# Retention chunks staggered on TensorE and VectorE, and the sample states' decay on GpSimd

**Profile.** How to read it: one execution, slowest core, us unless ns; L and a number is a source line. 1 busy time by engine, 2 the same in 40 slices (tenths; PEclk the granted TensorE clock), 3 DMA queues, 4 the chain that set the end, 5 groups by cost and what they waited for, 6 DMA issues and landing times. The chain is left out here.

```text
span 1487.3 us, 27099 instructions
## 1 busy us (share of the span) xinstructions
PE 1405.3 (94%) x10150; PEld 1216.6 (82%) x10150; DVE 556.1 (37%) x1102; ACT 417.2 (28%) x622; POOL 193.6 (13%) x309
## 2 busy tenths in 40 slices
PE   6999999999999999999997768999899999999995
PEld 6999999999987647777773445567699999999994
DVE  3332323322251338893112446452533333322224
ACT  4333333212241231100131001340734343322223
POOL 0000000033213102212113212102500000000011
PEclk9999999999999989999998978999999999999998
DMA  5222222233322328888365744501022222223221
GB/s 190 84 86 84 85 85 84 68 115 106 94 67 75 103 73 261 261 267 265 133 220 188 244 149 170 194 6 57 29 85 85 85 86 93 89 68 90 87 80 60
DMA packets 65352, 176.76 MB, mean 119 GB/s; under 512 B 9681, under 2 KB 13778, under 8 KB 65042
## 3 DMA queue, kind: packets, MB, share of 16 engines
q1 hardware_dynamic: 49874, 131.30, 27.1%
q0 software_dynamic: 14560, 40.96, 8.4%
q10 hardware_dynamic: 864, 3.80, 0.7%
HBM read 169.00 MB, written 7.02 MB: 118 GB/s over the span
## 5 line engine op out<-in xcount | busy, mean ns | idle before, releaser
L365 PE MATMUL ps<-x_high,w_high 128*128 128x280 f32 (+1 forms) x1408 | 413.9, 294 | 17.8 <-DVE x_low L1078 10.6
L365 PE MATMUL ps<-x_high,w_low 128*128 128x280 f32 (+1 forms) x1408 | 411.0, 292 | 0.0
L365 PE MATMUL ps<-x_low,w_high 128*128 128x280 f32 (+1 forms) x1408 | 410.9, 292 | 0.0
L1072 DVE TENSOR_TENSOR w_low<-wring,w_high 128x1024 fp32r<-128x1024 f32 (+1 forms) x136 | 163.0, 1199 | 508.5 <-ACT w_high L839 508.4
L365 PEld LDWEIGHTS ps<-x_high,w_high 128*128 128x128 f32 x1408 | 267.9, 190 | 22.8 <-issue 13.6
L365 PEld LDWEIGHTS ps<-x_low,w_high 128*128 128x128 f32 x1408 | 268.0, 190 | 0.0
L365 PEld LDWEIGHTS ps<-x_high,w_low 128*128 128x128 f32 x1408 | 267.4, 190 | 0.0
L365 PE MATMUL ps<-xbuf,wring 128*128 128x280 f32 x1056 | 262.6, 405 | 1.2 <-ACT aux L839 0.9
L839 ACT ACTIVATE w_high<-wring 128x1024 fp32r<-128x1024 f32 (+1 forms) x136 | 140.7, 1035 | 423.7 <-PE ps L365 422.7
L365 PEld LDWEIGHTS ps<-xbuf,wring 128*128 128x128 f32 x1056 | 197.5, 191 | 58.3 <-issue 9.2
L365 PE MATMUL ps<-h_high,w_low 128*128 128x280 f32 (+1 forms) x704 | 203.8, 289 | 0.0
(11 more groups left out here) (190 smaller groups left out, 1184.5 us busy)
## 6 DMA issues: line engine op xcount, KB each, us to landing
wring<-in_wg SPq DMA_DIRECT2D x44, 512.0 KB, 3.4
wring<-in_wu SPq DMA_DIRECT2D x44, 512.0 KB, 3.4
wring<-in_w_in SPq DMA_DIRECT2D x33, 512.0 KB, 4.1
wring<-in_wd SPq DMA_DIRECT2D x32, 512.0 KB, 3.5
dring<-in_k_pool POOLq DMA_DIRECT2D x64, 256.0 KB, 4.5
dring<-in_k_pool SPq DMA_DIRECT2D x64, 256.0 KB, 3.9
dring<-in_v_pool POOLq DMA_DIRECT2D x64, 256.0 KB, 4.3
dring<-in_v_pool SPq DMA_DIRECT2D x64, 256.0 KB, 3.9
```

Source lines behind the costliest of these rows:

```text
L365: return nc.tensor.matmul(out, lhs, rhs, start=start, stop=stop, **kw)
L1072: v.tensor_tensor(wl[:, to, 0:n], w4[:, s, 0:n], wh[:, to, 0:n].bitcast(F32), ALU.subtract) \
```

**Starting point.**

| | before |
|---|---|
| median of the runs | 1487.87 us |
| the profiled execution's own time | 1489.0 us |
| its span | 1487.3 us |
| mean granted clock of TensorE | 0.972 |
| PE busy | 1405.3 us (94%) |
| DVE busy | 556.1 us (37%) |
| ACT busy | 417.2 us (28%) |
| POOL busy | 193.6 us (13%) |
| HBM read, written | 169.00 MB, 7.02 MB |

**Task.**

```python
def _retention_chunk(q, k, v, s_prev, lg):
    ...
    inner = jnp.einsum('bnhd,bmhd->bhnm', q, k) * decay[None]
    intra = jnp.einsum('bhnm,bmhe->bnhe', inner, v)
    ...
    cross = jnp.einsum('bnhd,bhde->bnhe', q, sp) * xi[None, :, :, None]
    ...
    s_new = jnp.exp(L * lg)[None, :, None, None] * sp + jnp.einsum('bmhd,bmhe->bhde', k * zeta[None, :, :, None], v)
    return intra + cross, s_new

def _mixer_out(att, ret, g, w_out):
    ...
    mu = jnp.mean(ret, axis=-1, keepdims=True)
    var = jnp.mean(jnp.square(ret - mu), axis=-1, keepdims=True)
    retn = ((ret - mu) * lax.rsqrt(var + GN_EPS)).reshape(B, T, RET_WIDTH).astype(g.dtype)
    y = jnp.concatenate([att.reshape(B, T, ATT_WIDTH), jax.nn.silu(g) * retn], axis=-1)
    return y @ w_out
```

**Modification.** The prompt's loop is staggered on both engines. TensorE issues the next chunk's `ret_in` right behind this chunk's state, and `ret_out` of the chunk before behind that; one value page of eight moves behind the loop. VectorE scales the next chunk's scores and keys ahead of this chunk's statistics, and gates the chunk before between its statistics and its normalization, which are two functions now. Outputs alternate between PSUM banks 2 and 6. For the samples, the state's product with its decay goes from VectorE to GpSimd, for all eight states ahead of their stores.

```diff
             new_state(0, META, vrt)
+            ret_in(real(0), P)
             for t in TILES:
-                ret_in(real(t), P)
                 value_pages(1)
 ...
-                    o = ps[:, 2, hd * P:(hd + 1) * P]
+                    o = ps[:, 2 + 4 * (t % 2), hd * P:(hd + 1) * P]
 ...
                 new_state(t + 1, P, vr[:, t, :])
-                value_pages(1)
-                ret_out(t)
-                pe.wait_ge(sem("mixr_done"), t + 1)
+                if t < 3:
+                    ret_in(real(t + 1), P)
+                    value_pages(1)
+                if t:
+                    ret_out(t - 1)
+            ret_out(3)
+            pe.wait_ge(sem("mixr_done"), 4)
             ret_in(SMP, NS)
 ...
-            def group_norm(cn, n, o_ps):
+            def group_stats(n, o_ps):
                 for hd in range(RH):
                     v.bn_stats(bn[0:n, 6 * hd:6 * hd + 6], o_ps(hd)).then_inc(own.sem, 1)
                 dve.wait_ge(own.sem, own.up(4))
                 for hd in range(RH):
                     last = v.bn_aggr(bag[0:n, 2 * hd:2 * hd + 2], bn[0:n, 6 * hd:6 * hd + 6])
                 last.then_inc(sem("bag_done"), 1)
+
+            def group_norm(cn, n, o_ps):
                 dve.wait_ge(sem("bag_done"), cn + 1)
 ...
+            def chunk_scale(t):
+                ret_scale(t, real(t), P, h4(dec, P), (h4(qx_b, P), h4(xi, P)), c("zeta"))
+
+            chunk_scale(0)
             for t in TILES:
-                ret_scale(t, real(t), P, h4(dec, P), (h4(qx_b, P), h4(xi, P)), c("zeta"))
+                def out_ps(hd):
+                    return ps[:, 2 + 4 * (t % 2), hd * P:(hd + 1) * P]
+
 ...
                 v.tensor_tensor(sr, sr, ps[:, 3, :], ALU.add).then_inc(sem("sr_done"), 1)
-                group_norm(t, P, lambda hd: ps[:, 2, hd * P:(hd + 1) * P])
-                gated(t, real(t), P, 5)
+                if t < 3:
+                    chunk_scale(t + 1)
+                group_stats(P, out_ps)
+                if t:
+                    gated(t - 1, real(t - 1), P, 5)
+                group_norm(t, P, out_ps)
+            gated(3, real(3), P, 5)
 ...
                 o = st_ap(b)
-                seq(v.tensor_tensor(h4(o, P), h4(o, P), gam[:, 8:12].unsqueeze(2).broadcast_to([P, RH, P]), ALU.mult))
+                dve.wait_ge(sem("st_aged"), b + 1)
                 dve.wait_ge(sem("dst_full"), b + 1)
                 v.tensor_tensor(o, o, ps[:, 2 - b % 2, :], ALU.add).then_inc(sem("st_new"), 1)
 ...
+            for b in range(NB):
+                pool.wait_ge(sem("cross_full"), b + 1)
+                o = st_ap(b).rearrange("p (h m) -> p h m", h=RH)
+                pool.tensor_tensor(o, o, c("gam")[:, 8:12].unsqueeze(2).broadcast_to([P, RH, P]), ALU.mult) \
+                    .then_inc(sem("st_aged"), 1)
             for b in range(NB):
                 pool.wait_ge(sem("st_new"), b + 1)
                 pool.dma_start(rs_o[b], st_ap(b)).then_inc(sem("st_out"), 16)
```

More of the change, by code:

```diff
@@ L1361, in _, with cross_ps @@
                 o = st_ap(b)
-                seq(v.tensor_tensor(h4(o, P), h4(o, P), gam[:, 8:12].unsqueeze(2).broadcast_to([P, RH, P]), ALU.mult))
+                dve.wait_ge(sem("st_aged"), b + 1)
                 dve.wait_ge(sem("dst_full"), b + 1)
                 v.tensor_tensor(o, o, ps[:, 2 - b % 2, :], ALU.add).then_inc(sem("st_new"), 1)
-            group_norm(4, NS, lambda hd: ps[0:NS, (3, 4, 5, 6)[hd], 0:P])
+            def cross_ps(hd):
+                return ps[0:NS, (3, 4, 5, 6)[hd], 0:P]
+            group_stats(NS, cross_ps)
+            group_norm(4, NS, cross_ps)
             gated(4, SMP, NS, 0)
```

**Estimate beforehand.** The prediction took a chain passing between TensorE and VectorE as the chunks' bound. From 1487.9 us it took 19 for the stagger and added 1.1 (page), 1 (waiting) and 0.5 (GpSimd decay): 1471.5 us, 8 in 10 between 1468.5 and 1477.

**After the run.** New time over old: 0.9898, so faster.

| | before | after |
|---|---|---|
| median of the runs | 1486.48 us (17 runs) | 1470.36 us (17 runs) |
| the profiled execution's own time | 1489.0 us | 1469.71 us |
| its span | 1487.3 us | 1468.0 us |
| mean granted clock of TensorE | 0.972 | 0.979 |
| DVE busy | 556.1 us | 553.4 us |

The ratio of the times is 0.9898, with a 95% interval from 0.9883 to 0.9913: the changed kernel is faster by 1.0%, 16.1 us by the medians. The runs of before spread over 1484.05 to 1490.92 us and those of the changed kernel over 1468.58 to 1485.00, so single executions are compared by stretches of the trace and not by their spans.

A forecast was written before the change was run, and what follows sets the result against it.

The forecast's parts named there:

- The bound is a chain between two engines, and its tail leaves the loop: 55.4 to 36 us: Prompt's four chunks: a TensorE-VectorE chain sets the time; taking its tail out of the loop saves 19 us.
- The clock: Staggered chunk loop: TensorE's work counted at full clock, about 7 us a turn; no lower clock charged.
- the old chunk's tail, 6.6 us: Chunk loop before: from the state's decay at 852.91 to the next scores at 859.50, rows normalized, turned and gated.
- One page more behind the loop: 1.1 us: Behind the prompt's loop: one value page more stands there, adding 1.1 us.
- Turns of 7.7 us, and 1 us for late pages: Staggered chunk loop: each turn estimated at 7.7 us, with 1 us allowed for waiting on value pages.
- that waiting: Chunk loop: 1 us allowed for value pages, about 10 MB needing 34 of the loop's 36 us.
- The cap of 290 GB/s: Chunks' page and state transfers: rate of the stretch with the busiest queues, used to get 34 us.
- The decay of the samples' states on GpSimd brings nothing and costs 0.5 us: Samples' batches: TensorE busy 17.55 of 17.60 us, so no gain; last product ends later, stores wait: 0.5 us.
- The price: Samples' states: 0.5 us for GpSimd's decay, with a product of 128x560 taking it 1.36 us.
- the way to the other side: Chunks and batches: transfers keep chunks at 14 us, GpSimd products over 2.5 us stretch batches 4 us: 1492 us; slower: 0.02.

**Why the prediction was right, and where it missed.**

The prediction said 1471.5 us (1468.5 to 1477), 16.4 us less than the 1487.87 us known then; measured were 1470.36 us and 16.1 us less (ratio 0.9898, 0.9883 to 0.9913). The main cause is that the normalized rows' turn and gate no longer stand between one chunk's state and the next chunk's scores and output, which also leaves TensorE without long waits in the loop and so at its full clock. A turn of the loop went from 13.9-14.4 us to 7.4-9.2, the four chunks from 55.45 to 37.61 us. With the stagger alone, the samples' states aged on VectorE as before, the kernel took 1470.91 us.

Step by step:

- *The bound is a chain between two engines, and its tail leaves the loop: 55.4 to 36 us.* The mechanism held and the size nearly: 37.61 us. It is the rows' part that counts. With only the next scores and keys ahead, and the rows still turned and gated in their own turn, the kernel took 1489.06 us against 1486.92 before, and its turns 14 us. Whether putting off the rows alone would do, with the scores where they were, was not tried.
- *The clock.* The prediction charged no clock below full for its turns and counted the old chunk's tail, 6.6 us, as a chain of waits. The first was right inside the loop (1.00). What it missed is how much of the old chunk was clock: with idle waits in each turn the granted clock was 0.74, a mean of stretches at the two levels, 1.2 and 2.4 GHz. The kernel before with nothing but useless products put into TensorE's wait took 1480.09 us, 6.8 us less, its turns 11.7 us, the chunks 47.69 us and the stretch behind them 1.91 us. By stretches, from the chunks' first scores to the samples' products: before 58.85 us, filled 49.60, changed 42.44, and changed with its last wait filled 40.87. So the clock cost the kernel before 9.3 us by this pair of traces (7.4 by another trace of the same code, 57.02 us), and the changed kernel still loses some 2.5 us to it. As an estimate from these traces, 5 to 7 us of the gain are clock and 9 to 10 are the new order of the work. The Trainium skill, "TensorE: Matmul & The Clock Gate", section "What's actually happening", says that the lower clock is the default and that activity releases it. The traces agree: a value page's products (a page is 1 MB for the samples' attention) took 1.94 us behind the wait for the rows, and with that wait filled 1.06 us.
- *One page more behind the loop: 1.1 us.* It cost 1.43 us (3.40 to 4.83). TensorE comes to this stretch out of the last 4.4 us wait, and the granted clock in it was 0.54; in the kernel before it was 0.50. With the waits ahead of it filled, the stretch took 1.91 us in the kernel before and 2.77 in the changed one, so the page more is 0.9 us at the full clock. The changed kernel still loses 2.1 us to the lower clock in this stretch, as the kernel before lost 1.5, and 0.5 in the tail ahead of it.
- *Turns of 7.7 us, and 1 us for late pages.* Both were off, and they cancelled. With the pages' transfers cut to a quarter the turns took 6.8 us, TensorE busy throughout, and the chunks 33.52 us. The work is thus 0.9 us a turn shorter than predicted, and the pages cost 4.1 us and not 1. The step that failed is that waiting, set at 1 us beside a count by which the whole loop's bytes need 34 of its 36 us. The bytes were as forecast (270 GB/s over 37.61 us, some 10 MB), but they were not wanted evenly: the first turn, 9.23 us, had an idle wait of 0.9 us for a page and a slow page in it, while the queues were full (a share of 1.02, 377 GB/s), and it had 2.4 of the 4.1 us. The cap of 290 GB/s, from a stretch in which the queues had a share of 0.86, was too low as well; a higher cap would have made the forecast wait smaller, not larger.
- *The decay of the samples' states on GpSimd brings nothing and costs 0.5 us.* It brought nothing: TensorE was busy for 17.7 of 18.4 us of the samples' batches with and without it. No cost can be seen either: the kernel before with this change alone took 1487.29 us, ratio 0.9999 (0.9984 to 1.0015), an interval of 2 us to either side, in which 0.5 us would be lost; but the batches' length is 18.39 us with it and 18.43 without. The price was taken from a 1.36 us product of 128x560; a product of 128x512 took GpSimd 1.03 us where nothing stood in its way. So the last state's sum began 17.78 us behind the batches' first products, and 17.82 us in the kernel before. The last store was issued 21.4 us behind them and not 18.8, but behind the batches the kernel before with this change alone took no longer, 577.4 against 578.0 us.

The terms as predicted came to 16.4 us less; the three stretches moved by 17.84 less, 1.43 more and 0.04 less, 16.4 us as well. That several terms off by 1 to 3 us gave the right sum is luck in part. Of the way to the other side, turns held at 14 us by the pages and GpSimd products over 2.5 us, neither came: the turns took 7.4 to 9.2 us and GpSimd's products 1.03 to 1.34.

What stays open: why the pages' transfers cost one turn 2.4 us and the others 0.6 and 1.05, and what their order has to do with it. No kernel with the pages in another order was tried.

**What to carry to other kernels.**

Before counting an idle wait in a loop as the wait alone, look at the granted clock of the work behind it: here products at half the clock were 2 us and more of a 14 us turn, and filling the wait with useless products got 6.8 us without reordering anything. When a loop-carried chain is cut, see that its longest wait leaves the loop (with the scores ahead and the rows still in their turn nothing was gained), then look at what the shorter loop asks of its transfers, and at the wait that is left at its end.

**What the runs showed of the hardware.**

- Beside GpSimd's products on SBUF, VectorE's product with a scalar per partition stretched. Three pairs of the changed kernel: GpSimd first, VectorE first, and one with starts 0.03 us apart:

```profile
876.85 1.04 POOL L1539 TENSOR_TENSOR dring<-dring,cst 128x512 f32<-128x512 f32 x1 [0.84 <-PE ps L365]
876.91 1.26 DVE L1371 TENSOR_SCALAR scr<-scr,cst 32x512 f32<-32x512 f32 x1
...
878.90 0.47 DVE L1371 TENSOR_SCALAR scr<-scr,cst 32x512 f32<-32x512 f32 x1
878.93 1.34 POOL L1539 TENSOR_TENSOR lg<-lg,cst 128x512 f32<-128x512 f32 x1 [1.03 <-PE ps L365]
...
885.12 1.34 DVE L1371 TENSOR_SCALAR scr<-scr,cst 32x512 f32<-32x512 f32 x1
885.15 1.04 POOL L1539 TENSOR_TENSOR lg<-lg,cst 128x512 f32<-128x512 f32 x1 [1.03 <-PE ps L365]
```

  In the batches six such products overlap with one of GpSimd, and each time one of the two takes clearly longer: VectorE's 1.25 to 1.34 us instead of 0.47 (four times), GpSimd's 1.23 and 1.34 us instead of 1.03. In five of them it is the one that starts second; in the last pair shown, with starts 0.03 us apart, it is VectorE's, which by the trace started first. The Trainium skill, "SBUF — State Buffer", section "Who interferes with whom", says that the two engines share a pair of ports, that an instruction of this kind can hold it throughout, and that the other then waits. The trace agrees in five of the six. The four longer products, 3.2 us together, took back over half of what the move gave VectorE in the batches: its busy time fell by 2.4 us (14.24 to 11.84) and not by the 5.4 us of eight decays. TensorE set the time there, so nothing was lost.
- The queues moved 377 GB/s over 9.2 us in the first turn of the changed kernel (a share of 1.02), and 330 GB/s in the first chunk of the kernel before (0.95). The 16 us stretch that the prediction took its cap from showed 290, at a share of 0.86.
